# A transformer layer on 8 NeuronCores: the order of steps in the opening and behind the last heads, dealt out anew on TensorE, ScalarE and VectorE

## The diff under test

It rewrites the list of steps up to head 0's transposes (`OPENING`) and from the last pair of heads on (`LATE`), puts two tables of limits for the chunks made ahead in place of the rule, one for ScalarE and one for VectorE (a number n at a step: make what has a free buffer, at most n chunks past the next one that TensorE needs, but never less than the next step needs), and moves single shares of steps:

- The roots are turned (`RT`, 0) ahead of the position sums. All eight Q chunks come ahead of U; the second quarter of the values is rounded ahead of the chunk and the position tile that stood before it.
- The high parts of the keys of heads 0 and 1 are made at step `("Q", 0, 0)` in one go, their low parts at `("U", 1, 0)` (before: at `RT` and at `("PS", 4)`).
- The values (0, 2) stand ahead of the gates, `CH` within gate 1, the scores of head 0 behind the first Fourier output, with the values (0, 3) behind them.
- A seventh high buffer, at 184 KB, is used until `("QT", 0)`.
- In the last pair the values (3, 1) stand ahead of the scores of head 7; `A` 0 comes whole ahead of `PV` 6, half of gate 3 between the two transposes of head 7, gate 3's second half ahead of `oT` 1, and `mT` 0 a step later. The gates' sigmoids move with it (`GATES`).
- The two gate biases lie one behind the other in HBM instead of side by side. Their loads are of the same size.

```diff
+OPENING = [
+    ("V", 0, 0), ("V", 0, 1), ("RT", 0), ("PS", 0), ("PS", 1), ("PS", 2), ("PS", 3), ("RT", 1), ("Q", 0, 0),
...
+LATE = [
+    ("V", 3, 0), ("T", 6, 0), ("V", 3, 1), ("S", 7), ("T", 6, 1), ("V", 3, 2), ("oT", 0), ("V", 3, 3), ("A", 0, 0),
...
+HI_LIMIT = {
+    ("QT", 0): 3, ("UT", 0): 6, ("UT", 1): 2, ("G", 1, 0): 5, ("F", 1, 0): 5, ("T", 6, 1): 6, ("V", 3, 3): 6,
...
+LO_LIMIT = {
+    ("PS", 0): 0, ("QT", 0): 3, ("QT", 1): 6, ("UT", 1): 2, ("G", 1, 0): 5, ("F", 1, 0): 5, ("T", 6, 1): 6,
...
+EARLY_VALUES = (("V", 0, 0), ("V", 0, 1))
+KEY_HIGHS = ("Q", 0, 0)
+KEY_LOWS = ("U", 1, 0)
...
-GATES = {("G", 1, 0): 0, ("V", 0, 3): 1, ("A", 1, 1): 2, ("G", 3, 1): 3}
+GATES = {("G", 1, 0): 0, ("F", 0, 1): 1, ("A", 0, 2): 3, ("T", 7, 0): 2}
...
-HI_POOL = [(64 + 4 * r, None, None) for r in range(HI_SLOTS)]
+HI_POOL = [(64 + 4 * r, None, None, None) for r in range(HI_SLOTS)] + [(184, None, None, ("QT", 0))]
...
+    needed = max([0] + [FIRST[a] + COUNT[a] for a in SCHEDULE[here + 1:here + 2] if COUNT[a]])
+    if s in limits:
+        after = next((FIRST[a] for a in SCHEDULE[here + 1:] if COUNT[a]), N_CHUNKS)
+        return min(n, max(needed, after + limits[s]))
+    return n if MAKES_CHUNKS[s] else min(n, needed)
...
-                if s[1] == 0 and s[2]:
-                    act.wait_ge(combed, s[2] + 1)
+                if s[1] == 0:
+                    act.wait_ge(x_inv, max(X_ORDER.index(2 * s[2] + i) for i in range(2)) + 1)
...
             position_hi(3)
+            values_hi(("V", 0, 1))
             his_until(9)
...
-                    for keys in KEYS_OF_HALF[c]:
+                elif s == KEY_HIGHS:
+                    for keys in KEYS_OF_HALF[0] + KEYS_OF_HALF[1]:
                         keys_hi(keys)
...
             position_lo(3)
+            values_lo(("V", 0, 1))
             los_until(9)
...
+                if s == KEY_LOWS:
+                    for keys in KEYS_OF_HALF[0] + KEYS_OF_HALF[1]:
+                        keys_lo(keys)
...
-                elif s == ("PS", SUMS - 1):
-                    for keys in KEYS_OF_HALF[0] + KEYS_OF_HALF[1]:
-                        keys_lo(keys)
+                elif s == ("Q", 0, 0):
                     dve.wait_ge(gain_in, 16)
                     dve.wait_ge(a_done, SUMS + 1)
...
-                    if s == ("V", 0, 2):
-                        slot_lows()
...
+                elif s == ("G", 0, 0):
+                    slot_lows()
...
-                sp.dma_start(gate[:], b_branch_gate[:, n * D:(n + 1) * D]).then_inc(bias_in[n], 16)
+                sp.dma_start(gate[:], b_branch_gate[n]).then_inc(bias_in[n], 16)
```

More of the change, by code:

```diff
@@ L729, in _ @@
                     nc.scalar.copy(q_hi[:, heads, :], tiles(bank(4 + c))).then_inc(q_his, 1)
-                elif kind == "V" and s != ("V", 0, 0):
+                elif kind == "V" and s not in EARLY_VALUES:
                     values_hi(s)
@@ L979, in _ @@
                     query_los(c)
[L980 to L982 removed]
+                elif kind == "V" and s not in EARLY_VALUES:
                     values_lo(s)
[L984 removed]
+                elif kind == "S":
+                    if c == 0:
                         dve.wait_ge(lam_exped, 1)
@@ L1436 @@
     shared = {f"in_{n}_dram": _np.ascontiguousarray(rows(inputs[n])) for n in ROWS}
+    gates = _np.asarray(inputs["b_branch_gate"]).reshape(2, D)
+    shared["in_b_branch_gate_dram"] = _np.ascontiguousarray(_np.stack([rows(g) for g in gates]))
     g_cols = _np.asarray(inputs["g_mix"]).reshape(KT, P).T
```

58 lines of the change are left out of this document (23 added, 35 removed), and 10 rows, old and new, of tables (LATE, LO_LIMIT, OPENING).

## What the kernel has to compute

```python
h = rmsnorm(x, g_mix[i]); u = h @ w_in[i]            # (1024, 1024) @ (1024, 4096): fourier | q | k | v
y_f = fourier_mix(u_f) @ w_fourier_out[i]            # real part of a 2-D DFT over positions and 128 channels
y_a = diff_attention(q, k, v, lam, slopes, g_subln[i], lam_init) @ w_attn_out[i]   # 8 heads, two softmaxes each
gates = jax.nn.sigmoid(h @ w_branch_gate[i] + b_branch_gate[i]).reshape(b, s, 2, d)
x = x + (gates[:, :, 0] * y_f + gates[:, :, 1] * y_a) @ w_o[i]
h2 = rmsnorm(x, g_ffn[i])
x = x + (jax.nn.silu(h2 @ w_ffn_gate[i]) * (h2 @ w_ffn_up[i])) @ w_ffn_down[i]     # D_FF = 2816
h3 = rmsnorm(x, g_ple[i])
x = x + jax.nn.sigmoid(h3 @ w_ple_gate[i]) * (p[i] @ w_ple_proj[i])
return rmsnorm(x, g_final)
```

## The kernel as it stood

| | us |
|---|---|
| median of 3 runs | 486.45 |
| the three runs | 472.89, 486.45, 487.31 |
| the profiled execution, its own time | 473.53 |
| its span on the slowest core (core 1) | 471.7 |
| spans of the eight cores | 465.7 to 471.7 |
| TensorE busy | 428.9 |
| VectorE busy | 321.0 |
| ScalarE busy | 257.9 |

### Its profile

The page is one execution under the profiler, slowest core; times in us unless marked ns, Lnnn a source line. Parts: engine busy times, 40 slices in busy tenths (PEclk is TensorE's granted clock), DMA queues, the critical chain, the costliest instruction groups (busy, mean ns, idle before and its releaser), DMA issues.

```text
span 471.7 us, 6362 instructions; the slowest of 8 cores (465.7 to 471.7 us)
## 1 busy us (share of the span) xinstructions
PE 428.9 (91%) x2392; PEld 365.5 (77%) x2392; DVE 321.0 (68%) x422; ACT 257.9 (55%) x356; POOL 27.3 (6%) x60
## 2 busy tenths in 40 slices
PE   1999748999969999999999999999879999999793
PEld 0889537789758888988999888978658888889682
DVE  2737788886598565245463365456897999878795
ACT  4665546666665343132433333356758978866583
POOL 0029200000000000000000000000000000000000
PEclk9999959999989999999999999999999999999898
DMA  7999736998876110021103103769999999999931
GB/s 217 333 325 331 195 94 191 311 283 283 204 241 181 48 31 15 1 89 46 44 1 87 48 1 108 217 162 316 337 300 300 325 327 334 322 315 340 335 121 46
DMA packets 25806, 92.05 MB, mean 195 GB/s; under 512 B 2992, under 2 KB 3248, under 8 KB 25776
## 3 DMA queue, kind: packets, MB, share of 16 engines
q1 hardware_dynamic: 25776, 91.64, 62.1%
HBM read 91.11 MB, written 0.52 MB: 194 GB/s over the span
## 4 chain that ended last, share of the span: by engine, by line
PE 65%; DVE 11%; DMA 10%; ACT 5%; POOL 4%; issue 3%; SPq 1%; POOLq 0%; ACTq 0%; DVEq 0%
PE banks L1109 58%; DVE w_lo L816 6%; DMA w_raw<-in_stream_dram 5%; PE banks L1283 3%; DMA xt_tile<-in_xt_dram 3%; PE banks L1132 2%; DMA x_tile<-in_x_dram 2%; ACT w_hi L646 2%; POOL x_rstd L584 2%; PE banks L1261 1%; DVE wt_lo L816 1%; DVE v L859 1%; POOL x_root L599 1%; POOL shifted L582 1%; POOL x_sign L596 1%
## 5 line engine op out<-in xcount | busy, mean ns | idle before, releaser
L816 DVE TENSOR_TENSOR w_lo<-w_raw,w_hi 128x1024 fp32r<-128x1024 f32 x148 | 174.3, 1220 | 27.8 <-ACT w_hi L646 26.8
L646 ACT CAST w_hi<-w_raw 128x1024 fp32r<-128x1024 f32 x148 | 149.5, 1051 | 26.7 <-DMA w_raw<-in_stream_dram 14.7
L1109 PE MATMUL banks<-w_hi,h_hi 128*128 128x256 f32 (+1 forms) x304 | 92.9, 306 | 2.6 <-DVE w_lo L816 2.6
L1109 PE MATMUL banks<-w_lo,h_hi 128*128 128x256 f32 (+1 forms) x304 | 92.0, 303 | 0.0
L1109 PE MATMUL banks<-w_hi,h_lo 128*128 128x256 f32 (+1 forms) x304 | 91.9, 302 | 0.0
L1109 PEld LDWEIGHTS banks<-w_hi,h_hi 128*128 128x128 f32 x304 | 58.5, 193 | 5.3 <-issue 2.2
L1109 PEld LDWEIGHTS banks<-w_hi,h_lo 128*128 128x128 f32 x304 | 58.6, 193 | 2.2
L1109 PEld LDWEIGHTS banks<-w_lo,h_hi 128*128 128x128 f32 x304 | 58.6, 193 | 1.9
L859 DVE SCALAR_TENSOR_TENSOR v<-banks,x_rstd,v 128x256 fp32r<-128x256 f32 x32 | 14.0, 479 | 41.7 <-ACT v L678 41.5
L678 ACT ACTIVATE v<-banks,x_rstd 128x256 fp32r<-128x256 f32 x32 | 13.4, 468 | 47.6 <-PE banks L1109 47.6
L1109 PE MATMUL banks<-h_hi,w_hi 128*128 128x512 f32 x96 | 38.0, 396 | 0.0
(11 more groups left out here) (211 smaller groups left out, 722.7 us busy)
## 6 DMA issues: line engine op xcount, KB each, us to landing
w_raw<-in_stream_dram SPq DMA_DIRECT2D x148, 512.0 KB, 9.2
xt_tile<-in_xt_dram SPq DMA_DIRECT2D x8, 512.0 KB, 12.7
x_tile<-in_x_dram SPq DMA_DIRECT2D x8, 512.0 KB, 15.5
gain_mix<-in_g_mix_dram SPq DMA_DIRECT2D x1, 512.0 KB, 18.2
gate_f<-in_b_branch_gate_dram SPq DMA_DIRECT2D x1, 512.0 KB, 22.1
distance<-const_distance_dram SPq DMA_DIRECT2D x1, 512.0 KB, 10.4
gate_a<-in_b_branch_gate_dram SPq DMA_DIRECT2D x1, 512.0 KB, 13.6
...
```

The lines of the kernel that those rows point to most:

```text
L646: nc.scalar.copy(w_hi_buf[at][:], w_raw[RAW_HOME[j][0]][:]).then_inc(w_hi, 1)
L816: return nc.vector.tensor_tensor(dst, src, hi.bitcast(F32), ALU.subtract)
L1109: ins = nc.tensor.matmul(out_ap, a, b, start=first and q == 0, stop=last and q == 2)
```

## Measured

New time over old: 0.9633, so faster.

| | before | changed |
|---|---|---|
| median, us | 479.67 (4 runs, 472.57 to 487.31) | 455.37 (4 runs, 453.33 to 457.58) |
| the profiled execution | 473.53 | 455.61 |
| its spans by core | 465.7 to 471.7 | 449.0 to 453.8 |

The ratio is 0.9633, with a 95% interval of 0.9585 to 0.968: 3.7% less time. Two of the runs of before (486.45 and 487.31) lie 14 us above the other two; the ratio compares executions in which TensorE's clock was not held down on a die. Predicted were 456 us and 0.84 for faster.

The account below looks back on a forecast made before the run. TensorE was taken to wait for VectorE, through the order of its queue. From 473.5 us, 15.7 (opening), 0.5 (head 6's wait) and 1.5 (late waits) were taken off: 455.8, say 456, range 449 to 469.

Parts of the forecast that it names:

- opening: Everything up to head 0's transposes, which were to start at 121.5 instead of 137.23: 15.7 us saved.
- VectorE decides U: Ahead of U, VectorE's queue of 16.4 us from 54.0 sets U's start at 70.4 instead of 74.44.
- Rival A: VectorE's queue less dense than counted, hand-overs to ScalarE failing: opening saves 9.4, time 462 us; chance 0.18.
- The new wait: At the first turn of the roots, 46.87 us, TensorE waits 1.5 us for GpSimd's last inverse root.
- From U to the transposes: From U at 70.4 to head 0's transposes at 121.5, with VectorE's queue full and the 3.24 us wait gone.
- The clock: In the opening the full clock was assumed; up to 3.9 us of the saving could be lost otherwise.
- rival D: Slower: the new wait at 46.87 brings the clock down to 1.2 GHz, 491 us if it holds to the gates; chance 0.03.
- one of the signs that I had named for being wrong: In the opening, a clock of 0.5 for more than 5 us would show the prediction wrong.
- The late waits: Behind the last heads, waits of 1.65, 1.34 and 1.47 us shrink; TensorE saves 3.5, of which 1.5 was taken.
- Rival B: Behind the last heads, the late waits go in full, 6 us instead of 1.5: 451 us; chance 0.05.
- Rival C: Within 2%: the Q, U and G chunks run out of loads, half the saving goes, 464 to 466; chance 0.12.
- another sign that I had named: Ahead of head 0, chunks waiting for loads would show the prediction wrong.

Follow-up runs that it names:

- free cores of chip 2: Whole change measured again against the kernel before, on chip 2's cores with mean clock 0.975 or more: 450.9 us against 469.0.
- The run without the cover for the softmax: Whole change, but values (0, 3) and head 0's scores stand ahead of the four F products again: free cores 455.9 us against 450.9.
- its halves: Kernel before with only the opening changed, or only the part from head 6's values on, chip 1: ratios 0.9659 and 0.9904.

## Afterwards

### Why the prediction came out right, and where it didn't

**The sum.** Predicted 17.7 less than the profiled execution, measured 17.9; 18.1 on the free cores of chip 2. The parts: opening 15.7 predicted, 16.5 in the result's profile and 17.0 by experiment; late 0.5 + 1.5 = 2.0 predicted, 1.1 by experiment. These are two errors of about 1 us with opposite signs. That the sum is off by only 0.2 is luck; that it lies within 2 is not.

**VectorE decides U (right).** U was put at 70.4 and came at 69.23. VectorE has no gap from 51.2 to 75.4; it was free 0.6 earlier than I counted (53.39). Rival A (a queue with gaps, 462) is out: the keys' low parts, 2.49 us, moved U by 2.4.

**The new wait (right on core 0, too even for the rest).** 1.5 predicted, 1.56 measured, but 0 to 4.2 on other cores and in other executions. I carried it inside the count. Where it is 2.9 or less it costs U nothing (19.50 to 19.57 from the last `comb`); where it is 3.4 to 4.2 the clock falls behind it and U comes 0.8 to 1.2 us later.

**From U to the transposes (right in sum).** 51.1 predicted, 51.5 measured. The 0.7 us wait at gate 1 never came, and the second transpose waits 0.26 instead of 0.87. That VectorE's softmax is covered by values and chunks made ahead holds, with 5.0 us (standard error 1.1) as its worth: a wait like that of 3.24 us and what the clock loses behind it. This second part was missing in my account of before, where I had read the windows of 60 us and not those of 130.

**The clock (right on five cores of eight).** I took the full clock for the whole opening. It stayed at 1.00 on core 0, whose span is the time, and on four more. On cores 2 and 4 it was 0.50 for 5 us and more behind the new wait, which is the start of rival D and, taken by its words, one of the signs that I had named for being wrong. It came back by itself, and of its price 1.1 to 1.2 us reached U. The run without the cover for the softmax shows the same: behind a wait of 3.52 us the clock is 0.58 over 5 us, and some 2 us are lost beyond the wait. The Trainium skill (TensorE: Matmul & The Clock Gate, section "HAM oscillation — how this bites in real kernels") ties the fall to long idle gaps. The waits of 3.39 and 3.52 us agree with it; the fall at 61 us in the kernel before, behind waits of 1.62 and 1.81, came with shorter ones, and a wait of 3.13 near 420 us, on core 0 of the whole change measured again, left the clock at 1.00.

**The late waits (mechanism right, size off).** TensorE saved 4.1 to 4.2 where I said 3.5, and the stretch from the last values to the last wait is as long as before: 292.26 to 421.17 is 128.9 us, before 309.91 to 439.07, 129.2. I had said within 2, which holds on the other cores too (125.1 to 126.4, before 127.1 to 128.5). But I put the give-back at 2 of 3.5, and it was 4.1 of 4.7 (with the 0.51 of head 6), because the longer wait (2.4 of it) also pulls the clock down behind it (most of the other 1.7). This is the term that was mis-sized; by it 0.6 would be left, by the means of the cores it is 1.1. Rival B (all of it) is out wherever TensorE runs at 1.00 in the feed-forward; on chip 1, where it doesn't, the late part brought 4.7.

**The load rate (right).** The windows of the late stretch show 0.99 to 1.01 of the DMA engines and 318 to 335 GB/s. The late vectors did not quite fit ahead of the last values: from 280 to 295 us the rate was 235 to 276 GB/s, not the 314 I used. Rival C (the opening runs out of loads, 464) did not happen: TensorE waits 0.27 us at most between the first turn and U. But ScalarE waited 2.55 for a load at 75.88, ahead of head 0, which was another sign that I had named; TensorE sees 0.22 of it. Both signs were set too sharp, as they name no price.

**What I did not see.** The median I had to predict depends on a clock that isn't the kernel's to set; 455.37 came from executions in which every core had 0.98 or more. On the two chips of the experiments the same change gives 0.972 (469.63 of 483.15), and as a product of its halves 0.957.
